# Transposing raw rows, with the norm's weights in the projection weights and the row factor applied at eviction

### What does this kernel compute?

```python
def rmsnorm(x, w):
    xf = x.astype(jnp.float32)
    y = xf * lax.rsqrt(jnp.mean(xf * xf, axis=-1, keepdims=True) + RMS_EPS)
    return (y * w.astype(jnp.float32)).astype(x.dtype)
...
        hn = rmsnorm(x, norm_mix[l])
        z = hn @ w_in[l] + b_in[l]
        mq, mk, mv, mo, mi, mf, aq, ak, av = jnp.split(z, split_pts, axis=-1)
        qk = jax.nn.silu(causal_conv(jnp.concatenate([mq, mk], axis=-1), conv_qk[l]))
        mq, mk = jnp.split(qk, 2, axis=-1)
        hm = mlstm_chunkwise(...)          # 4 heads of 128, chunks
        ...
        ha = swa_sink_attention(...)       # 8 heads of 64, window 128, sinks
        x = x + jnp.concatenate([hm, ha], axis=-1) @ w_out[l]
        x = x + hier_moe(rmsnorm(x, norm_ffn[l]), ...)   # 16 experts, top 2
    return rmsnorm(x, norm_final)
```

### Which lines change?

The rows are transposed as they come from memory. The norm's weights are turned into eight columns (`nmc`) and multiplied into the weights as they are split, and into the eight gate columns. ScalarE takes the squares after its evictions and after the split of group 0; the eight row factors are made at once, spread over all partitions by two products with a matrix of ones (`rfac`), and multiplied into the results when they leave PSUM. All evictions are now VectorE's; ScalarE adds the biases of `ak` and `aq` in a second step, and those of `mk` and `mq` go into the convolution's first instruction, with the padding set to minus the bias. The 512 KB copy of the norm's weights is gone, of the 660 KB of constants only the identity is loaded ahead of the rows, and TensorE begins with eight products of ones.

```diff
...
-        xs = at("xs", aq_at, [P, 2, D])
-        nmb = at("nmb", aq_at + 8 * KB, [P, D])
+        rdiag = at("rdiag", aq_at, [P, NT, P])
...
-        def emptied_by_act(n):
-            return JOBS[n][0] in ("ak", "aq", "mk", "mq")
-
         def emptied(n):
-
-            act = emptied_by_act(n)
-            return (s_eva if act else s_evd), sum(emptied_by_act(m) == act for m in range(n + 1))
+            return s_evd, n + 1
+
+        def biased(n):
+            return s_eva, sum(JOBS[m][0] in ("ak", "aq") for m in range(n + 1))
...
-                nc.scalar.activation(WP[:, g % 2, 4 * h:4 * h + 4, 0, :], wraw[:, h, :, :], ACT.Copy).then_inc(s_phi, 1)
+                for k in range(4 * h, 4 * h + 4):
+                    last = nc.scalar.activation(WP[:, g % 2, k, 0, :], wraw[:, h, k % 4, :], ACT.Identity,
+                                                scale=nmc[:, k:k + 1])
+                last.then_inc(s_phi, 1)
 
         def group_lo(dve, g):
             for h in range(2):
                 dve.wait_ge(s_phi, 2 * g + h + 1)
-                nc.vector.tensor_tensor(WP[:, g % 2, 4 * h:4 * h + 4, 1, :], wraw[:, h, :, :],
-                                        WP[:, g % 2, 4 * h:4 * h + 4, 0, :].bitcast(fp32),
-                                        ALU.subtract).then_inc(s_plo, 1)
+                for k in range(4 * h, 4 * h + 4):
+                    last = nc.vector.scalar_tensor_tensor(WP[:, g % 2, k, 1, :], wraw[:, h, k % 4, :],
+                                                          nmc[:, k:k + 1], WP[:, g % 2, k, 0, :].bitcast(fp32),
+                                                          ALU.mult, ALU.subtract)
+                last.then_inc(s_plo, 1)
...
-            for i in range(2):
+            for i in range(NT):
                 sp.dma_start(XT[:, i, :], x2d[i * P:(i + 1) * P, :]).then_inc(s_xin[i], 16)
-            sp.dma_start(cst[:, :], consts).then_inc(s_cst, 16)
-            for i in range(2, NT):
-                sp.dma_start(XT[:, i, :], x2d[i * P:(i + 1) * P, :]).then_inc(s_xin[i], 16)
+            sp.dma_start(wg8[:, :, :], w_in_v[:, :, C_G:C_G + TG]).then_inc(s_wg8, 16)
...
+                    sp.dma_start(cst[:, P:], consts[:, P:]).then_inc(s_cst, 16)
...
-            for i in range(NT):
-
-                pool.wait_ge(s_ssq, i + 1)
-                nc.gpsimd.tensor_scalar(stat[:, 8 + i:9 + i], stat[:, i:i + 1], 1.0 / D, EPS,
-                                        ALU.mult, ALU.add).then_inc(s_var, 1)
-                pool.wait_ge(s_var, i + 1)
-                nc.gpsimd.tensor_tensor(stat[:, 16 + i:17 + i], stat[:, 8 + i:9 + i], stat[:, 32:33],
-                                        ALU.pow).then_inc(s_rstd, 1)
+            pool.wait_ge(s_ssq, 1)
...
+            pool.wait_ge(s_ssq, NT)
+            nc.gpsimd.tensor_scalar(stat[:, 8:16], stat[:, 0:8], 1.0 / D, EPS, ALU.mult, ALU.add).then_inc(s_var, 1)
+            pool.wait_ge(s_var, 1)
+            nc.gpsimd.tensor_tensor(stat[:, 16:24], stat[:, 8:16], stat[:, 32:40], ALU.pow).then_inc(s_rstd, 1)
...
-            act.dma_start(nmb[:, :], bcast(norm_mix, D)).then_inc(s_nmb, 16)
+            act.dma_start(cst[:, 0:P], consts[:, 0:P]).then_inc(s_nmb, 16)
+            act.dma_start(nmr[:, :], bass.AP(norm_mix.tensor, norm_mix.offset, [[P, KD], [1, P]])).then_inc(s_nmb, 16)
+            for i in range(NT):
+                evac_x_hi(act, i)
+                if i == 1:
+                    act.wait_ge(s_nmt, 1)
+                    A(nmc, PS[:, 6, 0:KD], ACT.Copy).then_inc(s_nmc, 1)
+            act.wait_ge(s_wgn, 1)
+            act.wait_ge(s_set, 3)
+            A(gate_cols(0), wg8_if, ACT.Copy).then_inc(s_wgh, 1)
+            act.wait_ge(s_nmc, 1)
+            group_hi(act, 0)
             for i in range(NT):
                 act.wait_ge(s_xin[i], 16)
                 if i >= 1:
                     act.wait_ge(s_ssq, i)
                 A(junk[:, :], XT[:, i, :], ACT.Square, accum_out=stat[:, i:i + 1]).then_inc(s_ssq, 1)
-                if i >= 1:
-                    evac_x_hi(act, i - 1)
-                if i == 6:
-                    act.wait_ge(s_wg8, 16)
-                    act.wait_ge(s_set, 4)
-                    A(gate_cols(0), wg8_if, ACT.Copy).then_inc(s_wgh, 1)
-            group_hi(act, 0)
-            evac_x_hi(act, NT - 1)
-            act.wait_ge(s_cols_ps, 1)
+            act.wait_ge(s_cols_ps, 2)
             A(cols[:, :], PS[:, 4, 0:45], ACT.Copy).then_inc(s_cols, 1)
             group_hi(act, 1)
+            act.wait_ge(s_rps, 2)
+            for t in range(2):
+                A(rfac[:, 512 * t:512 * t + 512], PS[:, 6 + t, :], ACT.Copy).then_inc(s_rfac, 1)
...
-                act.wait_ge(s_job, n + 1)
-                bank = PS[:, n % 4, :]
-                A(akb[0:QC, 0, QC + 512 * t:QC + 512 * t + 512], bank[0:QC, :], ACT.Identity, bias=cols[0:QC, 44:45])
-                A(akb[QC:P, 1, QC + 512 * t:QC + 512 * t + 512], bank[QC:P, :], ACT.Identity,
-                  bias=cols[QC:P, 44:45]).then_inc(s_eva, 1)
+                act.wait_ge(*emptied(n))
+                upper = akb[0:QC, 0, QC + 512 * t:QC + 512 * t + 512]
+                lower = akb[QC:P, 1, QC + 512 * t:QC + 512 * t + 512]
+                A(upper, upper, ACT.Identity, bias=cols[0:QC, 44:45])
+                A(lower, lower, ACT.Identity, bias=cols[QC:P, 44:45]).then_inc(s_eva, 1)
             group_hi(act, 2)
             for p in range(A_PAIRS):
                 for t in range(2):
                     n = JOBS.index(("aq", p, t))
-                    act.wait_ge(s_job, n + 1)
-                    A(aqQ[:, p // 2, 8 * t:8 * t + 8, p % 2, :], PS[:, n % 4, :].rearrange("p (c q) -> p c q", q=QC),
-                      ACT.Identity,
-                      bias=cols[:, 40 + p:41 + p]).then_inc(s_eva, 1)
...
-                if j < 32 and emptied_by_act(n):
-                    kind, h, t = JOBS[n]
-                    f = h if kind == "mq" else 4 + h
-                    order = j // 2
-                    if t == 0 and order >= 2:
-                        act.wait_ge(s_conv, order - 1)
-                    if j < 2:
-                        act.wait_ge(s_set, 2)
-                    act.wait_ge(s_job, n + 1)
-                    A(pre[:, order % 2, 3 + 512 * t:515 + 512 * t], PS[:, n % 4, :], ACT.Identity,
-                      bias=cols[:, 32 + f:33 + f]).then_inc(s_eva, 1)
...
+            def rows_of(t):
+                return rfac[:, 512 * t:512 * t + 512]
+
             for i in range(NT):
-                dve.wait_ge(s_rstd, i + 1)
-                if i >= 2:
-                    dve.wait_ge(s_job, 2 * (i - 1))
-                V.scalar_tensor_tensor(xs[:, i % 2, :], XT[:, i, :], stat[:, 16 + i:17 + i], nmb[:, :],
-                                       ALU.mult, ALU.mult).then_inc(s_xs, 1)
-                if i >= 1:
-                    evac_x(i - 1)
-                if i == 6:
-                    dve.wait_ge(s_wgh, 1)
-                    V.tensor_tensor(gate_cols(1), wg8_if, gate_cols(0).bitcast(fp32),
-                                    ALU.subtract).then_inc(s_wgl, 1)
+                evac_x(i)
+            dve.wait_ge(s_wg8, 16)
+            dve.wait_ge(s_nmc, 1)
+            V.tensor_tensor(wg8[:, :, :], wg8[:, :, :], nmc.unsqueeze(2).to_broadcast([P, KD, TG]),
+                            ALU.mult).then_inc(s_wgn, 1)
+            dve.wait_ge(s_wgh, 1)
+            V.tensor_tensor(gate_cols(1), wg8_if, gate_cols(0).bitcast(fp32), ALU.subtract).then_inc(s_wgl, 1)
             group_lo(dve, 0)
-            evac_x(NT - 1)
             dve.wait_ge(s_rb_ps, 1)
             V.tensor_copy(rbrow[:, :], PS[0:8, 5, 0:192]).then_inc(s_rb, 1)
+            dve.wait_ge(s_rstd, 1)
+            V.tensor_tensor(rdiag[:, :, :], ident.unsqueeze(1).to_broadcast([P, NT, P]),
+                            stat[:, 16:24].unsqueeze(2).to_broadcast([P, NT, P]), ALU.mult).then_inc(s_rdiag, 1)
             group_lo(dve, 1)
+            dve.wait_ge(s_cols, 2)
+            V.tensor_scalar(cpad, cols[:, 32:40], -1.0, None, ALU.mult)
+            link(V.tensor_tensor(cbias, cols[:, 0:8], cols[:, 8:16], ALU.add))
+            link(V.tensor_tensor(cbias, cbias, cols[:, 16:24], ALU.add))
+            link(V.tensor_tensor(cbias, cbias, cols[:, 24:32], ALU.add))
+            link(V.tensor_tensor(cbias, cbias, cols[:, 32:40], ALU.mult))
...
-                V.tensor_scalar(rowI[:, half], PS[0:H, n % 4, :], gbias[0:H, :], None, ALU.add)
-                V.tensor_scalar(rowF[:, half], PS[32:32 + H, n % 4, :], gbias[32:32 + H, :], None,
-                                ALU.add).then_inc(s_evd, 1)
+                dve.wait_ge(s_rfac, t + 2)
+                V.tensor_tensor(rowI[:, half], PS[0:H, n % 4, :], rows_of(t)[0:H, :], ALU.mult)
+                V.tensor_tensor(rowF[:, half], PS[32:32 + H, n % 4, :], rows_of(t)[32:32 + H, :],
+                                ALU.mult).then_inc(s_evd, 1)
...
+            for t in range(2):
```

(131 more changed lines are left out.)

### Where does the old version spend its time?

How to read it: one execution, slowest core, us unless ns; L and a number is a source line. 1 busy time by engine, 2 the same in 40 slices (tenths; PEclk the granted TensorE clock), 3 DMA queues, 4 the chain that set the end, 5 groups by cost and what they waited for, 6 DMA issues and landing times.

```text
span 1014.9 us, 15628 instructions
## 1 busy us (share of the span) xinstructions
PE 950.9 (94%) x5069; PEld 784.7 (77%) x5070; DVE 624.2 (62%) x977; ACT 439.1 (43%) x648; POOL 270.4 (27%) x306
## 2 busy tenths in 40 slices
PE   4899999999999899999839999999999999999896
PEld 3498777779999778888737778888887788778674
DVE  5515157775343887667678896564556565586556
ACT  5322244443223432222235774545436554474553
POOL 2300000000000010001025875323415644474434
PEclk8699999999999999989958999999999999999998
DMA  7422111112203732123458999688678896897676
GB/s 280 113 73 62 48 37 41 42 42 74 84 21 126 246 139 84 63 93 117 170 213 306 358 360 380 217 260 262 186 249 241 252 334 179 275 313 266 188 238 241
DMA packets 86290, 184.55 MB, mean 182 GB/s; under 512 B 8371, under 2 KB 29056, under 8 KB 86242
## 3 DMA queue, kind: packets, MB, share of 16 engines
q1 hardware_dynamic: 76114, 153.55, 43.2%
q0 software_dynamic: 9984, 29.84, 11.4%
q10 hardware_dynamic: 144, 0.52, 0.1%
HBM read 151.93 MB, written 31.40 MB: 181 GB/s over the span
## 4 chain that ended last, share of the span: by engine, by line
PE 79%; DVE 10%; issue 4%; ACT 3%; DMA 2%; POOL 1%; DVEq 0%; POOLq 0%; ACTq 0%
PE PS L1727 22%; PE PS L1729 21%; PE PS L1728 21%; PE PS L1998 2%; DVE WP L571 1%; PE PS L1980 1%; DVE WL L1540 1%; DMA xn_dram<-xnb 1%; PE PS L1965 1%; PE PS L1966 1%; PE PS L1845 1%; PE PS L1819 1%; PE PS L1734 1%; PE PS L1735 1%; PE PS L2035 1%
## 5 line engine op out<-in xcount | busy, mean ns | idle before, releaser
L1540 DVE TENSOR_TENSOR WL<-RAW,WH 128x2048 fp32r<-128x2048 f32 x94 | 214.0, 2289 | 93.7 <-ACT WH L1038 91.7
L1038 ACT ACTIVATE WH<-RAW 128x2048 fp32r<-128x2048 f32 x96 | 183.9, 1915 | 27.6 <-PE PS L1729 19.9
L1727 PE MATMUL PS<-WH,XH 128*128 128x512 f32 x400 | 165.0, 413 | 5.6 <-DVE XL L1605 2.4
L1729 PE MATMUL PS<-WH,XL 128*128 128x512 f32 x400 | 158.2, 396 | 0.0
L1728 PE MATMUL PS<-WL,XH 128*128 128x512 f32 x400 | 157.5, 394 | 0.0
L790 POOL TENSOR_TENSOR dst<-dst,stat 128x4 f32<-128x4 f32 x8 | 8.1, 1015 | 346.1 <-DVE dst L1503 346.1
L798 POOL TENSOR_TENSOR stat<-stat 128x1 f32<-128x1 f32 x92 | 69.9, 767 | 97.7 <-ACT YB L1124 78.8
L1727 PEld LDWEIGHTS PS<-WH,XH 128*128 128x128 f32 x400 | 76.2, 190 | 23.9 <-issue 10.5
L1729 PEld LDWEIGHTS PS<-WH,XL 128*128 128x128 f32 x400 | 75.9, 190 | 17.0
L1728 PEld LDWEIGHTS PS<-WL,XH 128*128 128x128 f32 x400 | 76.3, 191 | 13.6
L1727 PE MATMUL PS<-HNH,WP 128*128 128x512 f32 x208 | 83.8, 403 | 0.8 <-issue 0.8
(11 more groups left out here) (337 smaller groups left out, 1863.2 us busy)
## 6 DMA issues: line engine op xcount, KB each, us to landing
RAW<-in_w_gate_dram SPq DMA_DIRECT2D x32, 1024.0 KB, 9.9
RAW<-in_w_up_dram SPq DMA_DIRECT2D x32, 1024.0 KB, 10.1
RAW<-in_w_down_dram SPq DMA_DIRECT2D x32, 1024.0 KB, 5.0
wraw<-in_w_in_dram SPq DMA_DIRECT2D x22, 512.0 KB, 4.6
XT<-in_x_dram SPq DMA_DIRECT2D x8, 512.0 KB, 9.4
vo_dram<-vo SPq DMA_DIRECT2D x16, 256.0 KB, 2.1
wout<-in_w_out_dram SPq DMA_DIRECT2D x4, 1024.0 KB, 7.2
VM<-vo_dram SPq DMA_DIRECT2D x16, 256.0 KB, 6.1
```

The costliest lines, as they stand in the source:

```text
L1038: A(WH[:, d % SPLITS, :], RAW[:, j, :], ACT.Copy).then_inc(s_whi, 1)
L1540: V.tensor_tensor(WLS[d % SPLITS][:, :], RAW[:, TURN[d][1] if d else 0, :], WH[:, d % SPLITS, :].bitcast(fp32), ALU.subtract).then_inc(s_w ...
L1727: mm(bank, ah, bh, start=start, stop=False)
L1729: return mm(bank, al, bh, start=False, stop=stop)
```

### How fast was the old version?

| | before |
|---|---|
| median of 3 runs | 1011.49 us (1011.16 to 1014.11) |
| profiled execution | 1016.96 us, span 1014.9 us |
| busy: TensorE, VectorE, ScalarE, GpSimd | 950.9, 624.2, 439.1, 270.4 us |
| TensorE first busy | 9.68 us |
| TensorE busy in 15:32 us | about half of the time |
| TensorE busy in 60:120, 120:160, 160:200, 200:240 us | 60.0, 39.18, 39.29, 39.64 us |
| VectorE busy in 160:200, 200:240 us | 28.50, 29.58 us |
| granted clock | full up to 17 us, half from 17 to 40 us, full from 42 us |

### What was expected?

TensorE was taken as the limit from the first gate product on, so an earlier start moves the end. 14.7 - 1.8 - 0.7 - 6 gave about 6 us gained: 1005.0 us, between 999.5 and 1011.0.

### Faster or slower?

New time over old: 0.9957, so close to no change.

| | before | after |
|---|---|---|
| median of 20 runs each | 1012.40 us (1010.01 to 1015.65) | 1008.25 us (1004.10 to 1012.11) |
| ratio after to before | | 0.9957, 95% interval 0.9945 to 0.9969 |
| profiled execution | 1016.96 us, span 1014.9 us | 1007.17 us, span 1005.3 us |

The change saves 4.2 us (0.4%). Single executions of the changed kernel alone lie up to 8.0 us apart.

What follows compares the result with a forecast made beforehand.

Steps and rivals of the forecast that it cites:

- 14.7 us gained at the start: Before the gate products: 13.3 us from an earlier first gate product plus 1.4 us from fewer products at the slow pace.
- 2.5 us added on TensorE's path: On TensorE: 1.8 us for two fp32 products spreading the row factors, 0.7 us for one more step before the attention loop.
- 6 us lost in four slots of the attention loop: Slots where VectorE also splits weights: about 1.5 us more in each of four, all paid by TensorE.
- first gate product at 21.5 us: Start of TensorE's gate products: between 20 and 24.5 us, say 21.5, which is 13.3 us earlier than before.
- half of the clock ramp: First 14 or so gate products, 0.43 us apart against 0.23 later: denser transposes give back half, 1.4 us.
- two products that spread the row factors: Two fp32 products added on TensorE's path, estimated at 1.8 us.
- second step ahead of the loop: One more step on TensorE's path before the attention loop, 0.69 us.
- low split (0.8 us): VectorE in the weight-splitting slots: two passes of about 1.2 us become eight short ones, estimated 0.8 us more.
- eviction of the even job (0.69 us): VectorE in the weight-splitting slots: this eviction, 0.69 us on ScalarE until now, comes ahead of the scores.
- strongest way to the other side: VectorE falls behind in all eight conv slots, some 2.5 us each (20 us), giving 1019 us; chance of slower 0.09.
- idle time of 2.39 us: VectorE in an ordinary slot, before the scores' scaling: 2.39 us idle, so these slots can hide their eviction.

### Why was the prediction right in its direction, and which terms were wrong?

The change makes the kernel 4.2 us faster (ratio 0.9957, interval 0.9945 to 0.9969). The prediction had said 6 us faster, 1005.0 us, by three terms: 14.7 us gained at the start, 2.5 us added on TensorE's path, 6 us lost in four slots of the attention loop. All three had the right sign and too small a size: measured in the two traces they are 18.0, 3.1 and 9.9 us, which leaves a lead of 5.0 us at the end of the loop. That the total came out near the forecast is partly luck, as an error of 3.3 us on one side met errors of 0.6 and 3.9 us on the other.

**The main cause.** Two large effects oppose each other. The row factor's chain (squares, two GpSimd steps, scaling) no longer stands ahead of the transposes: the first gate product starts at 18.26 us instead of 34.80 us, the last ones 18.0 us earlier. Then the weight splits, cut from 4 wide instructions into 16 narrow ones per group (half of them on ScalarE) so that each can carry its norm weight, hold VectorE up in the four slots of the attention loop where it has a convolution to do as well. TensorE waits 8.7 us instead of 1.9 us for the probabilities there, and its clock falls twice: 9.9 us lost. With the wide splits back (the norm's weights left out of the projection weights) the wait was 2.6 us, no fall of the clock was seen in the loop, and the lead was still 14.8 us at its end. The narrow splits alone, put into the kernel before, raised its wait from 1.9 to 8.1 us and its time by 1.1% (0.7 to 1.4%).

**The start: too small by 3.3 us.** The forecast put the first gate product at 21.5 us: a first row tile at about 6 us, eight tiles at 1.5 to 2.0 us each, and 2 to 2.5 us more for the small split of the gate weights. Each of the three was counted too long. TensorE's first transposes started at 4.61 us. The last tile's split ended at 17.43 us, which is 1.60 us a tile; the third to the seventh tile came 1.27 us apart (starts at 8.05, 9.30, 10.58, 11.87, 13.14 us), and all transposes ran at the high clock, 1.06 us for eight. The gate products followed 0.8 us behind the last split. That mainly the chain, and not the shorter load queue, made the start earlier is shown by a run with the 512 KB and 595 KB loads back in front: the first gate product came at 21.8 us, 13.0 us ahead of before, so the order of the loads is worth 3.6 of the 16.5 us.

The half of the clock ramp that was forecast as given back (1.4 us) came in size: seven gate products at the low clock's pace of 0.43 us instead of fourteen. It came partly by luck. The clock was high during the transposes and fell in the wait of 2.34 us ahead of the gate products (low from 17.8 to 21.2 us). Of the six profiles with the new start four have such a fall in this wait or right behind it, and in the other two the clock stayed high though the wait was as long, 2.34 and 2.50 us.

**Added work on TensorE: too small by 0.6 us.** The two products that spread the row factors took 1.88 us (1.8 forecast), the second step ahead of the loop cost some 0.5 us of the lead (0.7 forecast). Overlooked was that the transposes of the small columns and the product for the bias table (0.26 and 0.49 us) had run while TensorE waited for the last row tile's split, and now stand between two busy stretches.

**The slots: too small by 3.9 us, in two steps.** The larger one, 3.1 us, is the clock: the prediction put what a wait does to it at nothing. The other, 0.8 us, is in the waits. In each of four slots 1.5 us more was forecast, from the low split (0.8 us) and the eviction of the even job (0.69 us). They measured 0.92 and 0.73 us, and one term was missing: VectorE's low split waits for the first half of ScalarE's high split, and four narrow instructions deliver it 0.64 us later than one wide one (the low split starts 2.00 us behind the transposes, and 1.36 us with the wide splits back). Moving the odd job's eviction off ScalarE gave 0.51 us back (1.87 us in the kernel before against the same 1.36 us). That is 1.84 us in three of the slots. In the fourth the forecast charged an eviction that was never moved: the even job there is one of the mLSTM values, VectorE's before the change too, and the wait grew by 1.28 us only. Together the four waits grew by 6.8 us.

So the moved evictions are nearly neutral (0.73 us lost, 0.51 us given back), which the prediction had not seen: with all 16 back on ScalarE, without the row factor, the wait was still 8.3 us.

**The clock.** Take the four waits of TensorE for the probabilities in eight profiles: the kernel before, the changed one and six variants of them. They were 1.9 us or longer in 16 cases, and in 7 of them the granted clock fell from 2.4 to 1.2 GHz right behind; in the 16 cases of 1.31 us or less it never fell there. When filling products cut the four waits to 1.3 us, at the same loss of lead by waiting (6.8 us), both falls were gone. All seven falls stand behind the third or the fourth wait (7 of the 8 long ones there), none behind the first or the second (0 of 8), which were about as long; why is open. One profile had a fall at 84 us with no long wait near, right behind 2 us of small products with four rows each, so other things may bring it down too.

The Trainium skill, "TensorE: Matmul & The Clock Gate", Part 1, says that the array's clock is set by how busy it has been recently. The traces agree: the stretch ahead of one fall had 1.91 of 4.00 us busy.

The Trainium skill, "VectorE: DVE Perf Modes", on the TRN2 errata, says that instructions of VectorE and ScalarE reading SBUF pay a fixed extra cost each, which weighs most on small operands. The traces agree: cutting two low splits of 1,024 columns into eight of 256 raised 2.27 to 3.19 us for the same columns, 0.15 us for each of the six more (part of it may be the other instruction, with its scalar).

**The forecast that did not come.** The strongest way to the other side was VectorE falling behind in all eight convolution slots. In the slots without a split TensorE waits for nothing after either: the transposes of chunks 0, 1, 3, 5 and 7 show no wait. The idle time of 2.39 us that VectorE has in such a slot took up the eviction, as forecast; 0.94 and 0.44 us of it were left in the slot at 154 us.

### What carries over to other kernels?

Work that is folded into another pass is not free when the fold cuts wide instructions into narrow ones: price the extra instructions on every engine of the hand-over, the first half's delay on the producer included, in the slot where the consumer has no idle time left. The gain of an earlier start is worth what the tightest later stage leaves of it, so follow the lead at matching points of both traces; one number for the whole kernel hid an 18 us gain and a 13 us loss. Where wide instructions and the fold can both be had (weights scaled outside the tight slots), some 10 us more are an estimate from this case (a lead of 14.8 instead of 5.0 us), less what the scaling costs elsewhere; that was not tried with the outputs kept.

### What did the runs show of the hardware?

Waits of about 2 us in an otherwise full stretch of TensorE can cost more than themselves: in the changed kernel two of four were followed by a fall of the granted clock, with 1.5 to 1.6 us lost each time. And a short load that is needed first can be held up by a long one: with 4 KB of norm weights queued behind 512 KB on the same queue, TensorE waited 3.3 us ahead of its first transposes.
